# The three products of the recurrent output's norm, moved from gpsimd to the vector engine

## The chip, the core and the metric

The kernel runs on one core of one Trainium2 chip. The metric is the device time of one execution in microseconds, lower is better. TensorE (PE) multiplies matrices, the vector engine (DVE), ScalarE (ACT) and gpsimd (POOL) work elementwise; each engine runs its own list of instructions in order and waits for others at semaphores. The SyncE queue (SP) issues the transfers.

## The reference

One encoder layer is computed for two groups of 512 tokens, in fp32, D = 1024: an input product, attention with 8 heads beside a bidirectional recurrence (HGRN2) with 4 heads of 128, an output product, an MLP of 4096 and a gated embedding. What the change touches is the norm of the recurrence's output, which is gained and gated and then goes into the output product beside the attention's output:

```python
o = hgrn_direction(q, ff, v, lb_fwd) + rev(hgrn_direction(rev(q), rev(fb), rev(v), lb_bwd))
o = rmsnorm(o, out_norm.reshape(HG_HEADS, HG_VAL)).astype(hq.dtype)
return o.reshape(B, S, HG_WIDTH) * jax.nn.silu(hg)
...
mix = jnp.concatenate([a, r], axis=-1) @ w_o[i]
```

The norm takes the mean of squares of each head's 128 values.

## The kernel before

Both groups are one array of 1024 tokens, in 8 query tiles of 128 (TT = 8). Stages follow each other: input product with the recurrence, latent products, attention (about 430 to 562 us of the profile), output product, MLP, embedding gate. Matrices are multiplied in three passes of rounded (high) and remaining (low) parts (`three_passes`, L48 to L52). ScalarE makes the high parts, and low parts are differences that gpsimd or the vector engine makes.

The attention stage is one loop of 64 steps, the same on every engine: step s is query tile t = s // 8 and head h = s % 8, and each engine's list is written out step by step (`pe_attention`, `act_attention`, `pool_attention`, `dve_attention`). For a step TensorE makes the scores of 128 queries and 512 keys (L1769), the vector engine takes the row maxima (`top_neg`, L1704), ScalarE the exponentials (L1590), TensorE transposes them (L1780), vector engine and ScalarE copy the transposed tiles (`prob_t`, even heads L1711, odd heads L1597), and TensorE multiplies two heads at a time by the values (`two_heads`, L1739). Each of these waits for the one before by a semaphore.

High and low parts of queries and keys are made in the same loop, shortly before they are needed: `score_parts` says in which step. ScalarE makes the high part at the end of its step (`score_high`, L1572), gpsimd the low part (`score_low`, L1579), of 96x512 each. Step 5 of a tile makes the first half of the next tile's queries, step 1 the second half; tile 0 makes most keys of the first group, and tiles 1 to 3 those of the second at steps 4, 6 and 7. TensorE's scores of step 0 of a tile wait for the queries made in step 5 of the tile before.

The norm of the recurrent output `recur` (one 128x512 tile per query tile, in SBUF) runs beside it. At step 2 ScalarE squares it (L1602), at step 3 the vector engine sums and scales (`hgrn_mean`, L1684, L1687) and gpsimd takes the root (`hg_rstd`, L1650). At steps 4, 5 and 6 gpsimd makes three products in place, each ahead of the step's low parts (`hgrn_part`): by the root (L1631), by the gate (L1635) and by the gain (L1639). The semaphore `hg_done` counts the tiles that are ready.

The finished tiles are transposed by TensorE (`turn`, L1562): tiles 0 to 3 at step 3 of query tiles 4 to 7, the others in the output product. The vector engine's other work in the loop is, by step: at 1 the attention norm's scaling (`norm_scale`, L1677), at 2 a copy of the attention's output (`move_outputs`, L1695), which TensorE turns at step 3 (L1747), at 4 its scaling (`read_outputs`, L1664, L1666), at 6 a small mean (L1673), and from tile 4 on low parts of the transposed tiles at 5 and 7 (L1489).

```python
for s in range(STEPS):
    t, h = s // AH, s % AH
    if h in (4, 5, 6):
        hgrn_part(t, h - 4)
    ...
    for part in score_parts(s):
        score_low(pool, part)
```

Of the kernel before, what the change touches and what calls it, by code (L numbers as in the profile page):

```python
# [19 lines left out]
ALU = mybir.AluOpType  # L20
# [3 lines left out]
P = 128  # L24
# [10 lines left out]
AH = 8  # L35
HH = 4
HK = 128
# [17 lines left out]
def trunk_kernel(nc, x, p, norm_mix_pre, w_in, w_uq, w_ukv, att_out_norm, hg_lb, hg_out_norm,  # L55
                 w_o, norm_mix_post, norm_mlp_pre, w_up, w_down, norm_mlp_post, w_ple, w_ple_gate, norm_ple,
                 rope_cos, rope_sin, latent_gain, y):
    with ExitStack() as top:
# [3 lines left out]
        def sb(ctx, name, shape, dt=F32, side="left"):  # L62
            return ctx.enter_context(nc.sbuf_tensor(name, shape, dt, side=side))
# [12 lines left out]
        gain = sb(top, "gain", [P, D])  # L76
# [4 lines left out]
        recur = sb(top, "recur", [P, TT, HH, HK])  # L81
        recur_at_byte = nc.sbuf_base - 16384
        hg_vg = sb(top, "hg_vg", [P, 2, TT, SEQ])
# [5 lines left out]
        def at(name, shape, dt, offset):  # L89
            return nc.alloc_sbuf_tensor_at(name, shape, dt, offset=offset)  # L90
# [951 lines left out]
        def back_of():  # L1042
# [157 lines left out]
            def weight_of(raw):  # L1200
# [20 lines left out]
                if kind == "gate":  # L1221
# [5 lines left out]
            STEPS = TT * AH  # L1227
# [15 lines left out]
                    for n, o in ((2, hid_at + 8192), (3, x_at + 8192), (4, x_at + 24576))}  # L1243
# [17 lines left out]
                     for b in range(BLOCKS)]  # L1261
# [17 lines left out]
            hg_ssq, hg_mean, hg_rstd = (at(n, [P, TT * HH], F32, stat_at + 800 + 128 * i)  # L1279
                                        for i, n in enumerate(("hg_ssq", "hg_mean", "hg_rstd")))  # L1280
# [284 lines left out]
            def score_high(act, part):  # L1565
                raw, high_part, _ = score_slices(part)
                kind, one, two = part
                if kind == "q" and one + two >= 2:
                    act.wait_ge(s_full, (one - 1) * AH + 4 * two + 4)
                else:  # L1570
                    act.wait_ge(s_full, 2)
                act.activation(high_part, raw, ACT.Copy).then_inc(score_high_made, 1)  # L1572

            def score_low(pool, part):
# [3 lines left out]
                    pool.wait_ge(s_full, part[2] + 1)  # L1578
                pool.tensor_tensor(low_part_of, raw, high_part.bitcast(F32), ALU.subtract).then_inc(score_split, 1)  # L1579

            def act_attention(act):
                for s in range(STEPS + 3):
                    t, h = s // AH, s % AH
                    if s < STEPS:
                        act.wait_ge(top_made, s + 1)
                        if s >= 2:
                            act.wait_ge(pt_full, s - 1)
                        if h == 0 and t >= 2:
                            act.wait_ge(o_read, t - 1)
                        act.activation(prob[:, s % 2, :], ps[:, s % 2, :], ACT.Exp, bias=top_neg[:, s % 2:s % 2 + 1],  # L1590
                                       accum_out=prob_sum[:, t % 2, h:h + 1]).then_inc(p_made, 1)
                    r = s - 1
                    if r % 2 and 0 < r < STEPS:
                        act.wait_ge(pt_full, r + 1)
                        if r >= 2:
                            act.wait_ge(pv_done, r // 2)
                        act.activation(prob_t[:, 1, :, :].rearrange("p k q -> p (k q)"), ps[:, 3, :],  # L1597
                                       ACT.Copy).then_inc(pt_act, 1)
                    if h == 2 and t < TT:
                        if t:  # L1600
                            act.wait_ge(hg_summed, t)
                        act.activation(square_hg[:, :], recur[:, t, :, :].rearrange("p h v -> p (h v)"),  # L1602
                                       ACT.Square).then_inc(hg_squared, 1)
                    if h == 5 and 1 <= t < TT:
                        norm_square(act, t - 1)
                    if h == 4 and 4 <= t < 8:
                        turned(act, 0, t - 4)
                    for part in score_parts(s):
                        score_high(act, part)
                    if s in (STEPS - 4, STEPS - 2):  # L1610
                        high(act, (s - STEPS + 4) // 2)
                norm_square(act, TT - 1)
                act.wait_ge(squared6, TT)
                act.wait_ge(hg_summed, TT)

            def norm_square(act, t):
                act.wait_ge(o_read, t + 1)
                if t:
                    act.wait_ge(squared6, t)
                act.activation(square_att[:, :], att_out[:, t, :], ACT.Square, accum_out=ssq6[:, t:t + 1]).then_inc(squared6, 1)  # L1620

            def pool_attention(pool):
                def norm_root(t):
                    pool.wait_ge(mean6_made, t + 1)
                    pool.tensor_tensor(rstd6[:, t:t + 1], mean6[:, t:t + 1], minus_half[:, 0:1], ALU.pow).then_inc(rstd6_made, 1)

                def hgrn_part(t, part):
                    tile = recur[:, t, :, :]
                    if part == 0:
                        pool.wait_ge(hg_rstd_made, t + 1)  # L1630
                        pool.tensor_tensor(tile, tile, hg_rstd[:, t * HH:(t + 1) * HH].unsqueeze(2).broadcast_to([P, HH, HK]),  # L1631
                                           ALU.mult).then_inc(hg_scaled, 1)
                    if part == 1:
                        pool.wait_ge(hg_scaled, t + 1)
                        pool.tensor_tensor(tile, tile, hg_vg[:, 1, t, :].rearrange("p (h v) -> p h v", h=HH),  # L1635
                                           ALU.mult).then_inc(hg_gated, 1)
                    if part == 2:
                        pool.wait_ge(hg_gated, t + 1)
                        pool.tensor_tensor(tile, tile, gain[:, 0:HH * HK].rearrange("p (h v) -> p h v", h=HH),  # L1639
                                           ALU.mult).then_inc(hg_done, 1)  # L1640

                pool.wait_ge(gains_in, 32)
                for s in range(STEPS):
                    t, h = s // AH, s % AH
                    if h in (4, 5, 6):
                        hgrn_part(t, h - 4)
                    if h == 3:
                        cols = slice(t * HH, (t + 1) * HH)
                        pool.wait_ge(hg_mean_made, t + 1)
                        pool.tensor_tensor(hg_rstd[:, cols], hg_mean[:, cols], minus_half[:, 0:HH],  # L1650
                                           ALU.pow).then_inc(hg_rstd_made, 1)
                    if t and h == 7:
                        norm_root(t - 1)
                    for part in score_parts(s):
                        score_low(pool, part)
                low(pool, 0)
                low(pool, 1)
                norm_root(TT - 1)

            def dve_attention(dve):  # L1660
# [19 lines left out]
                def hgrn_mean(t):  # L1680
# [6 lines left out]
                    dve.tensor_scalar(hg_mean[:, cols], hg_ssq[:, cols], 1.0 / HK, EPS, ALU.mult,  # L1687
                                      ALU.add).then_inc(hg_mean_made, 1)

                def move_outputs(t):  # L1690

                    dve.wait_ge(pv_done, (t + 1) * AH // 2)
                    if t:
                        dve.wait_ge(o_turned, t)
                    dve.tensor_copy(out_t, ps[:, 4 + t % 2, :]).then_inc(o_moved, 1)  # L1695

                dve.wait_ge(gains_in, 32)
                for s in range(STEPS + 3):
                    t, h = s // AH, s % AH
                    if s < STEPS:  # L1700
                        dve.wait_ge(s_full, s + 1)
                        if s >= 2:
                            dve.wait_ge(p_made, s - 1)
                        dve.tensor_reduce(top_neg[:, s % 2:s % 2 + 1], ps[:, s % 2, :], AX.X, ALU.max,  # L1704
                                          negate=True).then_inc(top_made, 1)
                    r = s - 2
                    if r % 2 == 0 and 0 <= r < STEPS:
                        dve.wait_ge(pt_full, r + 1)
                        if r >= 2:
                            dve.wait_ge(pv_done, r // 2)  # L1710
                        dve.tensor_copy(prob_t[:, 0, :, :].rearrange("p k q -> p (k q)"), ps[:, 2, :]).then_inc(pt_dve, 1)  # L1711
                    if t and h == 2:
                        move_outputs(t - 1)
                    if t < TT:
                        if h == 3:
                            hgrn_mean(t)
                        if t and h == 4:
                            read_outputs(t - 1)
                        if t and h == 6:
                            norm_mean(t - 1)  # L1720
                        if 4 <= t < 8 and h in (5, 7):
                            low_half(dve, 0, t - 4, h // 7)
                    if t >= 2 and h == 1:
                        norm_scale(t - 2)
# [934 lines left out]
```

## Time and profile before

| | us |
|---|---|
| runs shown (3): lowest, median, highest | 1399.59, 1401.78, 1404.17 |
| the profiled execution's own time | 1404.84 |
| its span, first to last instruction | 1403.2 |
| TensorE busy in the span | 1371.2 (98%) |
| vector engine busy | 870.3 (62%) |
| ScalarE busy | 658.1 (47%) |
| gpsimd busy | 667.6 (48%) |
| mean granted clock of TensorE | 0.994 |

The profile is of one execution, and its durations belong to that one; the runs are other executions. A busy share is a mean over stages with different limits, so what holds in the attention stage is read from that stage's timelines. An idle time in a row stands in brackets, with what ended it.

### The profile page before, as it was taken

To read this page: it belongs to the slowest core of one execution; us is meant where nothing else is said; L and a number is where in the kernel's file an instruction comes from. 1 tells how busy PE (TensorE), PEld (TensorE's weight loads), DVE (VectorE), ACT (ScalarE), POOL (GpSimd) and SP (SyncE) were. 2 spreads that over 40 slices of the span, in tenths; PEclk is the share of its full clock that TensorE was granted. 3 is DMA by queue.
4 is the path that set the end of the run, shared out by engine and by line. 5 is a ranking of instruction groups with operands and counts; after the bars stand their busy time and mean duration, and the time that the engine had idled before them with its cause. 6 is when DMAs were issued, how large, how long until landed. Compare 5 with 4: busy or idle time off the path is not lost.

```text
span 1403.2 us, 19253 instructions
## 1 busy us (share of the span) xinstructions
PE 1371.2 (98%) x6900; PEld 1119.5 (80%) x6900; DVE 870.3 (62%) x1184; ACT 658.1 (47%) x1225; POOL 667.6 (48%) x532
## 2 busy tenths in 40 slices
PE   7999999999998999999999999999999999999997
PEld 5888888878855777888788888888888888878886
DVE  6125555434675777344684565656899888896374
ACT  6223233323436776445675545455454444545452
POOL 4374636346405755454577777775300443003480
PEclk9999999999999999999999999999999999999999
DMA  6221110112222000725443434335767744664252
GB/s 208 64 74 34 27 38 23 27 31 53 53 69 59 1 2 1 248 90 167 160 120 116 135 98 128 114 112 180 264 209 235 251 131 134 233 223 159 91 175 80
DMA packets 138255, 162.10 MB, mean 116 GB/s; under 512 B 16689, under 2 KB 82225, under 8 KB 138161
## 3 DMA queue, kind: packets, MB, share of 16 engines
q1 hardware_dynamic: 138160, 160.87, 36.5%
q8 instruction: 56, 0.92, 0.3%
q14 instruction: 39, 0.31, 0.1%
HBM read 139.86 MB, written 18.87 MB: 113 GB/s over the span
## 4 chain that ended last, share of the span: by engine, by line
PE 87%; DVE 5%; issue 3%; POOL 2%; ACT 1%; DMA 1%; SPq 0%; DVEq 0%; POOLq 0%; ACTq 0%
PE ps L50 24%; PE ps L52 24%; PE ps L51 24%; PE ps L921 4%; PE ps L1739 2%; PE ps L1780 2%; PE ps L1014 1%; PE ps L1562 1%; PE ps L968 1%; PE ps L953 1%; DVE op_low L2217 1%; DVE wy_low L2223 1%; PE ps L965 1%; PE ps L1011 0%; PE ps L1009 0%
## 5 line engine op out<-in xcount | busy, mean ns | idle before, releaser
L1462 POOL TENSOR_TENSOR wy_low<-w_raw,wy_high 128x512 fp32r<-128x512 f32 x107 | 159.0, 1488 | 184.6 <-ACT wy_high L1405 184.5
L50 PE MATMUL ps<-wy_high,op_high 128*128 128x512 f32 x448 | 175.2, 391 | 1.6 <-DVE wy_low L2223 1.2
L51 PE MATMUL ps<-wy_low,op_high 128*128 128x512 f32 x448 | 174.4, 389 | 0.0
L52 PE MATMUL ps<-wy_high,op_low 128*128 128x512 f32 x448 | 174.4, 389 | 0.0
L369 POOL TENSOR_TENSOR wx_low<-w_raw,wx_high 128x512 fp32r<-128x512 f32 (+1 forms) x64 | 84.6, 1328 | 144.0 <-ACT wx_high L471 144.0
L1405 ACT ACTIVATE wy_high<-w_raw 128x512 fp32r<-128x512 f32 x118 | 74.4, 631 | 154.2 <-PE ps L52 149.3
L1462 POOL TENSOR_TENSOR wy_low<-t_sum,wy_high 128x512 fp32r<-128x512 f32 x64 | 89.3, 1396 | 54.0 <-ACT wy_high L1405 54.0
L1405 ACT ACTIVATE wy_high<-w_sum 128x512 fp32r<-128x512 f32 x80 | 50.6, 632 | 119.8 <-PE ps L52 96.6
L1462 POOL TENSOR_TENSOR wy_low<-w_sum,wy_high 128x512 fp32r<-128x512 f32 x32 | 44.0, 1374 | 130.8 <-ACT wy_high L1405 130.8
L50 PE MATMUL ps<-h_high,wx_high 128*128 128x512 f32 (+1 forms) x256 | 102.7, 401 | 0.0
L50 PE MATMUL ps<-a_high,wy_high 128*128 128x512 f32 x256 | 100.1, 391 | 0.8 <-DVE hid L2134 0.8
L50 PEld LDWEIGHTS ps<-wy_high,op_high 128*128 128x128 f32 x448 | 84.1, 188 | 20.7 <-DVE wy_low L2223 2.8
L52 PE MATMUL ps<-h_high,wx_low 128*128 128x512 f32 (+1 forms) x256 | 99.8, 390 | 0.0
L51 PE MATMUL ps<-h_low,wx_high 128*128 128x512 f32 (+1 forms) x256 | 99.8, 390 | 0.0
L52 PE MATMUL ps<-a_high,wy_low 128*128 128x512 f32 x256 | 99.6, 389 | 0.0
L51 PE MATMUL ps<-a_low,wy_high 128*128 128x512 f32 x256 | 99.6, 389 | 0.0
L52 PEld LDWEIGHTS ps<-wy_high,op_low 128*128 128x128 f32 x448 | 84.1, 188 | 17.7
L51 PEld LDWEIGHTS ps<-wy_low,op_high 128*128 128x128 f32 x448 | 84.1, 188 | 17.2
L515 ACT ACTIVATE k_pick<-kk 128x512 f32<-128x512 f32 x56 | 36.0, 669 | 115.7 <-DVE kk L688 108.1
L50 PE MATMUL ps<-wy_high,a_high 128*128 128x512 f32 x224 | 88.5, 395 | 0.0
L52 PE MATMUL ps<-wy_high,a_low 128*128 128x512 f32 x224 | 87.4, 390 | 0.0
L51 PE MATMUL ps<-wy_low,a_high 128*128 128x512 f32 x224 | 87.2, 389 | 0.0
(274 smaller groups left out, 3472.6 us busy)
## 6 DMA issues: line engine op xcount, KB each, us to landing
w_raw<-in_w_down SPq DMA_DIRECT2D x127, 256.0 KB, 3.2
raw_more<-in_w_down SPq DMA_DIRECT2D x65, 256.0 KB, 3.4
w_raw<-in_w_up SPq DMA_DIRECT2D x64, 256.0 KB, 3.3
w_raw<-in_w_in SPq DMA_DIRECT2D x62, 256.0 KB, 2.8
w_raw<-in_w_o SPq DMA_DIRECT2D x32, 256.0 KB, 2.7
raw_more<-in_w_up SPq DMA_DIRECT2D x32, 256.0 KB, 3.4
w_raw<-in_w_ple_gate SPq DMA_DIRECT2D x32, 256.0 KB, 2.6
keep_h<-comb SPq DMA_DIRECT2D x26, 256.0 KB, 3.0
```

Source lines behind the costliest of these rows:

```text
L50: pe.matmul(out, stat_high, mov_high, start=start, stop=False)
L51: pe.matmul(out, stat_high, mov_low, start=False, stop=False)
L52: return pe.matmul(out, stat_low, mov_high, start=False, stop=stop)
L369: pool.tensor_tensor(out, raw, high.bitcast(F32), ALU.subtract).then_inc(w_low_made, 1)
L515: act.activation(k_pick[:, g, l % 2, :].rearrange("p (b h t) -> p b h t", h=2, t=1 << l), halves(kk, g, l, False), ACT.Copy).then_inc(k_pi ...
L921: last = pe.matmul(ps[:, 4 + g, ch * P:(ch + 1) * P], k_pick[:, g, l % 2, ch * P:(ch + 1) * P], halves(qq, g, l, True, ch, 1), start=True, ...
L953: last = pe.matmul(ps[:, (6 if g else 4) + d, i * P:(i + 1) * P], k_t[:, g, d, i, :], hg_vg[:, 0, CHUNKS * g + ch, j * HK:(j + 1) * HK], s ...
L965: pe.matmul(out, scores[:, g, ch, :], hg_vg[:, 0, CHUNKS * g + ch, j * HK:(j + 1) * HK], start=True, stop=False)
L1405: act.activation(out, tile_raw(tile), ACT.Copy).then_inc(high_made, 1)
L1462: pool.tensor_tensor(low_tile, tile_raw(tile), high_tile.bitcast(F32), ALU.subtract).then_inc(low_made, 1)
L1739: last = pe.matmul(ps[e * VD:(e + 1) * VD, 4 + t % 2, pair * P:(pair + 1) * P], v_att[:, t // QT * QT + k, head * VD:(head + 1) * VD], pro ...
L1780: last = pe.transpose(ps[:, 2 + r % 2, k * P:(k + 1) * P], prob[:, r % 2, k * P:(k + 1) * P], ident[:, :])
```

## The change

The three products go from gpsimd's list to the vector engine's, where they stand behind the step's row maxima and copy and ahead of all other work of the step. A new function gives the steps: tiles 0 to 2 are done at steps 4, 5 and 6 of the next query tile, tile 3 at steps 0, 1 and 2 of tile 4, tiles 4 to 7 at steps 4, 5 and 6 of their own tile. Roots and low parts stay where they were.

```diff
--- before.py
+++ after.py
@@ -1578,6 +1578,17 @@
                     pool.wait_ge(s_full, part[2] + 1)
                 pool.tensor_tensor(low_part_of, raw, high_part.bitcast(F32), ALU.subtract).then_inc(score_split, 1)
 
+            def recurrent_parts(step):
+
+                t, h = step // AH, step % AH
+                if t in (1, 2, 3) and h in (4, 5, 6):
+                    return [(t - 1, h - 4)]
+                if t == 4 and h in (0, 1, 2):
+                    return [(3, h)]
+                if t >= 4 and h in (4, 5, 6):
+                    return [(t, h - 4)]
+                return []
+
             def act_attention(act):
                 for s in range(STEPS + 3):
                     t, h = s // AH, s % AH
@@ -1624,26 +1635,9 @@
                     pool.wait_ge(mean6_made, t + 1)
                     pool.tensor_tensor(rstd6[:, t:t + 1], mean6[:, t:t + 1], minus_half[:, 0:1], ALU.pow).then_inc(rstd6_made, 1)
 
-                def hgrn_part(t, part):
-                    tile = recur[:, t, :, :]
-                    if part == 0:
-                        pool.wait_ge(hg_rstd_made, t + 1)
-                        pool.tensor_tensor(tile, tile, hg_rstd[:, t * HH:(t + 1) * HH].unsqueeze(2).broadcast_to([P, HH, HK]),
-                                           ALU.mult).then_inc(hg_scaled, 1)
-                    if part == 1:
-                        pool.wait_ge(hg_scaled, t + 1)
-                        pool.tensor_tensor(tile, tile, hg_vg[:, 1, t, :].rearrange("p (h v) -> p h v", h=HH),
-                                           ALU.mult).then_inc(hg_gated, 1)
-                    if part == 2:
-                        pool.wait_ge(hg_gated, t + 1)
-                        pool.tensor_tensor(tile, tile, gain[:, 0:HH * HK].rearrange("p (h v) -> p h v", h=HH),
-                                           ALU.mult).then_inc(hg_done, 1)
-
                 pool.wait_ge(gains_in, 32)
                 for s in range(STEPS):
                     t, h = s // AH, s % AH
-                    if h in (4, 5, 6):
-                        hgrn_part(t, h - 4)
                     if h == 3:
                         cols = slice(t * HH, (t + 1) * HH)
                         pool.wait_ge(hg_mean_made, t + 1)
@@ -1686,6 +1680,21 @@
                     dve.wait_ge(hg_summed, t + 1)
                     dve.tensor_scalar(hg_mean[:, cols], hg_ssq[:, cols], 1.0 / HK, EPS, ALU.mult,
                                       ALU.add).then_inc(hg_mean_made, 1)
+
+                def hgrn_part(t, part):
+                    tile = recur[:, t, :, :]
+                    if part == 0:
+                        dve.wait_ge(hg_rstd_made, t + 1)
+                        dve.tensor_tensor(tile, tile, hg_rstd[:, t * HH:(t + 1) * HH].unsqueeze(2).broadcast_to([P, HH, HK]),
+                                           ALU.mult).then_inc(hg_scaled, 1)
+                    if part == 1:
+                        dve.wait_ge(hg_scaled, t + 1)
+                        dve.tensor_tensor(tile, tile, hg_vg[:, 1, t, :].rearrange("p (h v) -> p h v", h=HH),
+                                           ALU.mult).then_inc(hg_gated, 1)
+                    if part == 2:
+                        dve.wait_ge(hg_gated, t + 1)
+                        dve.tensor_tensor(tile, tile, gain[:, 0:HH * HK].rearrange("p (h v) -> p h v", h=HH),
+                                           ALU.mult).then_inc(hg_done, 1)
 
                 def move_outputs(t):
 
@@ -1709,6 +1718,9 @@
                         if r >= 2:
                             dve.wait_ge(pv_done, r // 2)
                         dve.tensor_copy(prob_t[:, 0, :, :].rearrange("p k q -> p (k q)"), ps[:, 2, :]).then_inc(pt_dve, 1)
+                    if s < STEPS:
+                        for tile, part in recurrent_parts(s):
+                            hgrn_part(tile, part)
                     if t and h == 2:
                         move_outputs(t - 1)
                     if t < TT:
```

## Rows read from the trace of the kernel before

**Rows 1.** The page, part 1: busy time of each engine, share of the span, instructions

```profile
PE 1371.2 (98%) x6900; PEld 1119.5 (80%) x6900; DVE 870.3 (62%) x1184; ACT 658.1 (47%) x1225; POOL 667.6 (48%) x532
```

**Rows 2.** The chain of waits, 428 to 470 us: start, length in us, what

```profile
442.93 1.29 POOL recur L1635
...
463.41 1.25 POOL q_low L1579
...
464.70 0.51 PE ps L50
```

**Rows 3.** Timeline of gpsimd (POOL), tiles 0 and 1: start, length in us, line, operation

```profile
439.46 1.28 POOL L1579 TENSOR_TENSOR k_low<-k_t,k_high 96x512 fp32r<-96x512 f32 x1
...
445.40 1.25 POOL L1579 TENSOR_TENSOR q_low<-q_t,q_high 96x512 fp32r<-96x512 f32 x1
...
460.89 1.27 POOL L1579 TENSOR_TENSOR k_low<-k_t,k_high 96x512 fp32r<-96x512 f32 x1 [0.68 <-ACT k_high L1572]
...
463.36 1.29 POOL L1579 TENSOR_TENSOR q_low<-q_t,q_high 96x512 fp32r<-96x512 f32 x1
```

**Rows 4.** Timeline of ScalarE (ACT), tiles 0 and 1

```profile
440.19 0.62 ACT L1572 ACTIVATE k_high<-k_t 96x512 fp32r<-96x512 f32 x1
...
441.89 0.63 ACT L1572 ACTIVATE q_high<-q_t 96x512 fp32r<-96x512 f32 x1
...
462.64 0.62 ACT L1572 ACTIVATE q_high<-q_t 96x512 fp32r<-96x512 f32 x1
```

**Rows 5.** Timeline of TensorE (PE), 425 to 515 us

```profile
443.92 0.60 PE L1780 MATMUL ps<-ident,prob 128*128 128x128 f32 x4
446.71 0.79 PE L50 MATMUL ps<-k_high,q_high 96*128 96x512 f32 x1 [2.19 <-POOL q_low L1579]
...
453.10 0.60 PE L50 MATMUL ps<-k_high,q_high 96*128 96x512 f32 x1
...
468.16 0.48 PE L50 MATMUL ps<-k_high,q_high 96*128 96x512 f32 x1
...
479.64 0.49 PE L50 MATMUL ps<-k_high,q_high 96*128 96x512 f32 x1
```

**Rows 6.** Busy time by stretch: PE, PEld, DVE, ACT, POOL, granted clock, DMA

```profile
445.00:446.00 1.00, 0.00 (x0) 0.00 (x0) 0.00 (x0) 1.00 (x3) 1.00 (x2) 1.00 0.03 8
...
448.00:449.00 1.00, 1.00 (x9) 0.71 (x10) 0.60 (x1) 0.00 (x0) 1.00 (x1) 0.50 0.00 0
...
460.00:475.00 15.00, 14.77 (x126) 11.19 (x125) 11.04 (x20) 11.96 (x29) 11.38 (x11) 1.00 0.00 1
```

**Rows 7.** Timeline of the vector engine (DVE), 1030 to 1050 us

```profile
1030.10 0.69 DVE L2217 TENSOR_TENSOR op_low<-op_sum,op_high 128x512 fp32r<-128x512 f32 x1
1030.71 0.69 DVE L2223 TENSOR_TENSOR wy_low<-w_sum,wy_high 128x512 fp32r<-128x512 f32 x1
```

**Rows 8.** Timelines of gpsimd and the vector engine, 965 to 972 us

```profile
968.68 1.30 POOL L1462 TENSOR_TENSOR wy_low<-w_sum,wy_high 128x512 fp32r<-128x512 f32 x1 [1.90 <-ACT wy_high L1405]
971.28 1.61 POOL L1462 TENSOR_TENSOR wy_low<-w_sum,wy_high 128x512 fp32r<-128x512 f32 x1 [1.29 <-ACT wy_high L1405]
...
969.06 1.47 DVE L2194 TENSOR_TENSOR w_sum<-w_raw 128x512 f32<-128x512 f32 x1
```

**Rows 9.** Timeline of the vector engine, tile 1

```profile
459.20 0.69 DVE L1711 COPY prob_t<-ps 128x512 f32<-128x512 f32 x1 [0.41 <-PE ps L1739]
...
460.64 0.68 DVE L1704 TENSOR_REDUCE top_neg<-ps 128x1 f32<-128x512 f32 x1
```

**Rows 10.** Timelines of vector engine, TensorE and gpsimd, tile 4

```profile
500.77 0.68 DVE L1695 COPY w_raw<-ps 128x512 f32<-128x512 f32 x1
...
504.92 0.69 DVE L1711 COPY prob_t<-ps 128x512 f32<-128x512 f32 x1 [0.41 <-PE ps L1739]
...
501.61 0.60 PE L1747 MATMUL ps<-ident,w_raw 128*128 128x128 f32 x4
...
502.94 1.02 POOL L1650 TENSOR_TENSOR hg_rstd<-hg_mean,minus_half 128x4 f32<-128x4 f32 x1 [1.63 <-DVE hg_mean L1687]
```

## The prediction

> **What bounds the kernel now.** The page's first part is read first: TensorE is busy for 98% of the span [rows 1], so only time in which TensorE waits, or runs at the lower clock, can be won, and whatever makes it wait anew is lost. The change lies in the attention stage, from about 430 to 562 us. The chain of waits for that stage comes next [rows 2]. In query tile 0 it runs through gpsimd: a product of the recurrent output (L1635), low parts, then TensorE's scores. In tile 1 a product and then a low part of the queries (q_low) stand there again, with TensorE at 464.70; tiles 2 and 3 repeat tile 1 one tile later. So gpsimd's products do stand ahead of low parts for which TensorE waits. The timelines of the single engines then show by how much.
>
> **Tile 0, the wait.** Gpsimd's queue runs k_low (439.46), product, k_low, product (442.93), k_low, q_low (445.40) [rows 2, 3]. Without the products the next k_low waits for its rounded part from ScalarE, which ends at 440.19 + 0.62 = 440.81; then k_low 440.85 to 442.09, k_low to 443.33, q_low to 444.59 (its rounded part ends at 441.89 + 0.63 = 442.52) [rows 4]. It ended at 445.40 + 1.25 = 446.65: it comes 2.06 us earlier. TensorE idled 2.19 us there [rows 5], and its transposes begun at 443.92 end at 444.52, so all 2.06 count. **Gain 2.06.**
>
> **Tile 0, the clock.** In 445 to 446 TensorE does nothing; from 447 to 453 (six equal rows, of which one stands here) the granted clock is 0.50, the lower level of 1.2 GHz, and 1.00 before [rows 6]. Two steps of the loop took 453.10 - 446.71 = 6.39 us there and 468.16 - 464.70 = 3.46 at full clock in tile 2's start [rows 2, 5]: the clock cost 2.93. With the idle stretch gone TensorE works from 443.92 on as densely as in later tiles, which keep 1.00 (the stretch 460 to 475) [rows 6]. **Gain 0 to 2.93**; the value taken is below.
>
> **The price of a product on the vector engine.** Nearest are other two-input operations of the same shape, all in SBUF: 0.69 us each, and they follow each other at 1030.71 - 1030.10 = 0.61 [rows 7]. I take 0.60 to 0.61 for what is queued behind one. The Trainium skill, page "VectorE: DVE Perf Modes", section "The DRAIN you can't avoid", says that the next operation does not start until the pipe is empty; by 0.69 a product instead of 0.61 the sum below would be some 0.7 us more (nine products on the chain). The row shows the overlap, and I keep it.
>
> **Vector engine against gpsimd.** A gpsimd low part ran from 968.68 to 969.98; the vector engine's w_sum (two inputs in SBUF) started at 969.06 and took 1.47, ending 0.55 after it instead of at 969.75. The other way round the low part of 971.28 took 1.61 in place of 1.30, behind another w_sum [rows 8]. So an operation of this kind and a gpsimd operation exclude each other, and the later one waits. Each of the three products has both inputs in SBUF. The Trainium skill, "SBUF — State Buffer", section "Who interferes with whom", has this as an exclusive lock for the whole instruction; if a full 0.69 followed the release, where the row has 0.55, each collision would cost 0.14 more and the seven below 1.0 together.
>
> **Tiles 1 to 3** (products of the tile before; their roots are long made, so no new wait). In tile 1 the vector engine copies at 459.20, then reads the outputs and takes the row maximum of step 5 at 460.64 without idling [rows 9]. The first product goes in behind the copy and moves that maximum to 461.24. The exponential on ScalarE and then q_high (462.64) hang on it back to back, so q_high goes to 463.24, its end to 463.86, and q_low can start at 463.89, where it started at 463.36 [rows 3, 4]. The second product meets the k_low of 460.89, which runs until 462.13, and ends near 462.7. So the maximum of step 6 starts at 462.6, which is still early enough for its exponential (ScalarE comes to that at 463.77), the copy behind it at 463.2 and the third product at 463.8. That one holds q_low off until 464.40: TensorE's scores start at 465.7 and not at 464.70. If q_low comes first, they start at 465.2. So 0.5 to 1.0 a tile; by the replay the product is first by 0.09 us, so I take 1.0: **cost 3.0**. The vector engine's idle time (15.0 - 11.04 = 3.96 us a tile [rows 6]) does not help, since it lies at other steps.
>
> **Tile 4.** It carries tile 3's products at steps 0 to 2 and its own at 4 to 6. The one of step 2 stands before move_outputs, which ended at 500.77 + 0.68 = 501.45 for TensorE's transposes of it at 501.61 [rows 10]: a slack of 0.16, so a product's 0.6 there costs 0.5, and the one of step 1, which delays the maximum of step 2, brings it to 0.8. Its own products cost 0.7. **Cost 1.5.** Its root is a new wait of the vector engine: gpsimd has it at 502.94 + 1.02 = 503.96, and the first product is due behind the copy of 504.92, at 505.5 [rows 10]; the outputs and maxima queued behind it wait for nothing. Tiles 5 to 7 repeat this.
>
> **Tiles 5 to 7.** The first product again moves the maximum of step 5 by 0.6 and through the exponential and q_high all of it reaches TensorE. Then q_low runs first and blocks the third product by up to 0.9 us, which makes the maximum of step 7 late and TensorE's transposes wait another 0.2; the last tile has no later steps to take this up. 0.8, 0.8 and 1.1: **cost 2.7.** Later readers of the products (the transposes for the output product) come three tiles later or behind the stage, and no DMA or queue of SP is touched.
>
> **The sum.** Cost 3.0 + 1.5 + 2.7 = 7.2, between 4.4 (0.5 in three tiles, 0.5 for move_outputs, 0.6 in four tiles: no collision counts) and 9.2 (0.6 + 0.6 in seven tiles, and 0.8). After the stage TensorE goes on without idling, so the shift reaches the end whole. Against the profiled execution (span 1403.2, 1404.84 with what lies around it) it is -2.06 - 2.93 + 7.2 = +2.2, or 1407.0. But the median of the runs shown is 1401.78, 3.06 below it and about one such loss of the clock, and the runs spread over 4.58. Whether they lost the clock is not shown, so I take half, 1.5: -2.06 - 1.5 + 7.2 = **+3.6, or 1405.4 us**, 0.26%. A measurement of this kernel can tell some 0.3%, 4.2 us.
>
> **Rivals.**
> - *Slower: the clock gives nothing back* (place: 446 to 453 us). If the timed runs before never lost it, or lose it still, the gain is 2.06 alone: +5.1, 1406.9 us. It decides as soon as less than 0.9 of the 2.93 comes back. For it: the median's 3.06. Against: the profiled execution did lose it, and one timed run is as long. Chance 0.40.
> - *No collisions*: products and low parts miss each other. Cost 4.4, gain 3.6: +0.8, 1402.6. Against: the replay puts them within 0.1 us. Chance 0.12.
> - *Faster: the products fall into the vector engine's idle time*, as the 3.96 us would allow, and the clock stays up: -2.06 - 2.93, 1396.8. Against: no idle time lies between the copy of step 4 and the maximum of step 5. Chance 0.06.
> - The forecast: 0.42. That the change doesn't do what it says can be left out: the same three products, on another engine.
>
> So faster 0.06; within 0.3% 0.42 + 0.12 = 0.54; slower 0.40. The range has both cost bounds: gain 5.0 at cost 4.4 is 1401.2, gain 2.06 at cost 9.2 is 1408.9; with half a microsecond or so for the median's own uncertainty, 1400.5 to 1409.5.
>
> **What would show it.** Right: in tile 0 the scores wait for q_low by less than 0.3 us and the clock stays at 1.00 through 445 to 460; tiles 1 to 3 take 15.4 to 16.0 us each from score to score where they took 479.64 - 464.70 = 14.94 [rows 2, 5]; products of 1.0 us and more, or q_low beyond 1.5, appear in the rows; the maximum of step 5 follows a product without idling. Wrong: tiles as long as before (idle time did cover the products), a vector engine waiting for a root, or the clock at 0.50 in tile 0 or 1 after all.

## The result, and the profile after

The changed kernel takes 1405.26 us in the median of its runs, the kernel before 1402.14: a ratio of 1.0023, 95% interval 1.0016 to 1.0030, so a little slower and within 0.3%. The forecast was 1405.4. One of the 16 timed runs of the changed kernel took 2298.72 us at a mean granted clock of 0.559 and is left out of the ratio; the other 15 lie between 1402.82 and 1406.97. The profiled execution took 1404.15 us with a span of 1402.5 and a mean granted clock of 0.997.

The page of the changed kernel, part 1, answers to [rows 1]: the vector engine is 18 us busier, gpsimd 25 us less, and TensorE's busy time is 4 us lower, in an execution whose mean granted clock was 0.997 against 0.994.

```profile
PE 1367.1 (97%) x6900; PEld 1115.3 (80%) x6900; DVE 888.3 (63%) x1208; ACT 658.1 (47%) x1225; POOL 642.5 (46%) x508
```

**Tile 0.** The next two fences are the timelines of gpsimd and TensorE there, and then the busy time by stretch (columns as in [rows 6]).

```profile
441.05 1.29 POOL L1579 TENSOR_TENSOR q_low<-q_t,q_high 96x512 fp32r<-96x512 f32 x1
...
442.39 0.50 PE L50 MATMUL ps<-k_high,q_high 96*128 96x512 f32 x1 [0.21 <-POOL q_low L1579]
```

```profile
445.00:446.00 1.00, 1.00 (x8) 0.82 (x7) 0.49 (x2) 0.99 (x2) 0.15 (x1) 1.00 0.00 0
445.00:462.00 17.00, 15.86 (x132) 12.01 (x131) 12.62 (x23) 13.01 (x30) 9.72 (x9) 1.00 0.01 1
448.00:449.00 1.00, 1.00 (x8) 0.81 (x7) 1.00 (x2) 0.93 (x4) 1.00 (x1) 1.00 0.00 0
```

Counted from the stage's first row maximum, q_low starts 441.05 - 428.57 = 12.48 us in, where it was 445.40 - 430.88 = 14.52 [rows 3]. The idle stretch of 2.19 us [rows 5] has become 0.21, and the granted clock is 1.00 where it was 0.50 [rows 6].

**Tile 1.** The vector engine's timeline, with its new products (`recur`), from the copy of step 4 on:

```profile
451.84 0.69 DVE L1720 COPY prob_t<-ps 128x512 f32<-128x512 f32 x1 [0.41 <-PE ps L1751]
452.45 0.68 DVE L1688 TENSOR_TENSOR recur<-recur,hg_rstd 128x512 f32<-128x512 f32 x1
...
453.88 0.68 DVE L1713 TENSOR_REDUCE top_neg<-ps 128x1 f32<-128x512 f32 x1
454.48 0.88 DVE L1692 TENSOR_TENSOR recur<-recur,hg_vg 128x512 f32<-128x512 f32 x1
...
456.49 0.67 DVE L1696 TENSOR_TENSOR recur<-recur,gain 128x512 f32<-128x512 f32 x1
```

From copy to row maximum it was 1.44 us [rows 9] and is 453.88 - 451.84 = 2.04: one product of 0.60 has come between, without an idle moment. Gpsimd and TensorE at the end of the same tile:

```profile
453.54 1.28 POOL L1579 TENSOR_TENSOR k_low<-k_t,k_high 96x512 fp32r<-96x512 f32 x1 [1.80 <-ACT k_high L1572]
456.59 1.70 POOL L1579 TENSOR_TENSOR q_low<-q_t,q_high 96x512 fp32r<-96x512 f32 x1 [1.77 <-ACT q_high L1572]
...
458.34 0.50 PE L50 MATMUL ps<-k_high,q_high 96*128 96x512 f32 x1 [0.46 <-POOL q_low L1579]
```

The third product started 0.10 us before q_low, which took 1.70 in place of 1.29 [rows 3], and TensorE waits for it. In tile 4 the third product of tile 3 stands ahead of the copy (`w_raw`) for TensorE's transposes, and in tiles 4 to 6 another third product is itself held by a q_low:

```profile
496.63 0.86 DVE L1696 TENSOR_TENSOR recur<-recur,gain 128x512 f32<-128x512 f32 x1
497.41 0.68 DVE L1704 COPY w_raw<-ps 128x512 f32<-128x512 f32 x1
...
506.54 1.53 DVE L1696 TENSOR_TENSOR recur<-recur,gain 128x512 f32<-128x512 f32 x1
...
498.15 0.66 PE L1759 MATMUL ps<-ident,w_raw 128*128 128x128 f32 x4 [0.51 <-DVE w_raw L1704]
```

**The balance by tile.** All kernels of this study are measured alike from their timelines: "tile 0" is from the stage's first row maximum to TensorE's scores of tile 1's step 0, a tile is from its scores of step 0 to the next tile's, and the stage is from the first row maximum to the last tile's reciprocal (`prob_inv`). Times in us.

| | tile 0 | 1 | 2 | 3 | 4 | 5 | 6 | stage |
|---|---|---|---|---|---|---|---|---|
| before | 15.83 | 17.99 | 14.94 | 14.95 | 15.80 | 15.80 | 15.79 | 131.71 |
| after | 13.82 | 15.95 | 15.94 | 15.96 | 17.34 | 16.56 | 16.56 | 133.83 |

Tile 0 gains 2.01 us. Tile 1 of before holds the clock's 2.93; without it, it would be 15.06, so the change costs 0.89 there, 1.00 and 1.01 in tiles 2 and 3, 1.54 in tile 4, 0.76 and 0.77 in tiles 5 and 6, and 1.09 in the last (from its first scores to the end 20.61 before, 21.70 after): 7.06 in all. The stage is 2.12 longer, and still the profiled execution is shorter than that of before. The difference lies outside the stage: that of before began 2.31 us later (first maximum at 430.88, against 428.57), and what follows it took 0.5 us longer. Of the 2.31, some 1.6 fall into 330 to 350 us, whose busy time by stretch (before, then after) shows mean clocks of 0.83 and 0.91 (an estimate: 0.08 of 20 us).

```profile
330.00:350.00 20.00, 20.00 (x106) 17.94 (x106) 5.30 (x10) 3.97 (x7) 13.05 (x9) 0.83 0.28 77
```

```profile
330.00:350.00 20.00, 20.00 (x115) 18.01 (x115) 6.97 (x13) 5.33 (x11) 14.37 (x9) 0.91 0.25 69
```

### The profile page after: what moved, and what is told of

It is laid out like the page before. It is cut to its first block, busy times and chain, and to the rows that moved or that the text cites. A ratio compares the mean times of both kernels' runs of the same rounds, so it can differ in the third digit from the quotient of the medians.

```text
span 1402.5 us, 19253 instructions
## 1 busy us (share of the span) xinstructions
PE 1367.1 (97%) x6900; PEld 1115.3 (80%) x6900; DVE 888.3 (63%) x1208; ACT 658.1 (47%) x1225; POOL 642.5 (46%) x508
## 4 chain that ended last, share of the span: by engine, by line
PE 86%; DVE 6%; issue 3%; ACT 2%; POOL 1%; DMA 1%; SPq 0%; DVEq 0%; POOLq 0%; ACTq 0%
PE ps L50 24%; PE ps L52 24%; PE ps L51 24%; PE ps L921 4%; PE ps L1751 2%; PE ps L1014 1%; PE ps L1562 1%; PE ps L1792 1%; PE ps L968 1%; PE ps L953 1%; DVE op_low L2229 1%; DVE top_neg L1713 1%; DVE wy_low L2235 1%; PE ps L965 1%; PE ps L1011 0%
```

## The experiments

The theory: the first product, ahead of step 5's maximum, costs 0.6 a tile through the exponential and q_high; the third, which collides with q_low, costs 0.4 more; tile 0's gain comes from the products leaving gpsimd's queue ahead of the low parts, whoever makes them. The rivals: that the price lies in the number of products on the vector engine, or in the order of gpsimd's queue alone, or that idle time could take them up. Each ratio is against the kernel before, in runs on the same chip.

**One product alone on the vector engine** (edit of the changed kernel; the other two are made by gpsimd at the same steps, behind the low parts):

```diff
 # dve_attention
-    hgrn_part(tile, part)
+    if part in (0,):
+        hgrn_part(dve, tile, part)
 # pool_attention, behind the step's score_low
+for tile, part in recurrent_parts(s):
+    if part in (1, 2):
+        hgrn_part(pool, tile, part)
```

> Of the three products only the first (by the root) is on the vector engine, at the changed kernel's steps; the second and third are on gpsimd at those steps, behind the step's low parts. Theory (the first product sits ahead of step 5's row maximum, 0.6 us a tile through the exponential and q_low; collisions with gpsimd's low parts are a second, smaller term): tiles 1 to 3 last 15.5 us from score to score (before 14.94, changed 15.95), no q_low over 1.35 us, tiles 5 to 7 last 0.6 longer than before, ratio to before 1.0005 (0.9995 to 1.0015). Rival 1 (collisions are the whole cost): tiles 14.9, ratio 0.9975. Rival 2 (each of the three products costs alike, by the vector engine's busy time): tiles 15.3, ratio 0.999.

Measured: ratio 1.0018 (1.0009 to 1.0027), above the expected range. Tile 1 takes 15.54 and tiles 5 and 6 0.59 more than before: the price of the first product, as expected. Tiles 2 and 3 take 16.43 and 16.46, 0.9 us above tile 1, which neither theory had; together 1.8 us, or 0.0013, as much as the ratio is off. The next run shows why.

**All three on gpsimd, at the changed kernel's steps, behind the low parts** (edit of the changed kernel):

```diff
 # dve_attention
-    if s < STEPS:
-        for tile, part in recurrent_parts(s):
-            hgrn_part(tile, part)
 # pool_attention, behind the step's score_low
+for tile, part in recurrent_parts(s):
+    hgrn_part(pool, tile, part)
```

> All three products stay on gpsimd, at the changed kernel's steps (tiles 0 to 2 one tile later, tile 3 at the start of tile 4), behind the step's low parts. Theory: the gain of tile 0 without the vector engine's cost: q_low in tile 0 awaited for less than 0.3 us, clock 1.00 through 445 to 460, tiles 1 to 7 as before (14.9 and 15.8), ratio 0.9973 (0.9965 to 0.998). Rival (the gain of tile 0 needs the work off gpsimd, or ScalarE's rounded parts held q_low anyway): ratio 0.999 to 1.001.

Measured: ratio 0.9993 (0.9983 to 1.0004), no measurable gain. The theory's 0.9973 was missed, and the number is that of the rival. But the rival's reason is out: tile 0 takes 13.82 and tile 1 14.91, so tile 0's gain needs no vector engine. It is spent later: tiles 2 and 3 take 15.84, and tile 4 16.48. The timelines of gpsimd, the vector engine and TensorE in tile 2, and the vector engine's scaling there in the kernel before:

```profile
459.54 1.28 POOL L1604 TENSOR_TENSOR recur<-recur,gain 128x512 f32<-128x512 f32 x1
460.78 0.55 POOL L1651 TENSOR_TENSOR y_stat<-y_stat,minus_half 128x1 f32<-128x1 f32 x1
461.29 1.28 POOL L1579 TENSOR_TENSOR k_low<-k_t,k_high 96x512 fp32r<-96x512 f32 x1
...
461.36 1.75 DVE L1688 SCALAR_TENSOR_TENSOR hg_vg<-hg_vg,y_stat,gain 128x512 f32<-128x512 f32 x1 [0.20 <-POOL y_stat L1651]
463.04 0.68 DVE L1715 TENSOR_REDUCE top_neg<-ps 128x1 f32<-128x512 f32 x1
...
464.58 0.66 PE L1791 MATMUL ps<-ident,prob 128*128 128x128 f32 x4 [0.69 <-ACT prob L1616]
...
468.61 0.83 DVE L1677 SCALAR_TENSOR_TENSOR hg_vg<-hg_vg,y_stat,gain 128x512 f32<-128x512 f32 x1
```

The third product stands ahead of the attention norm's small root (`y_stat`). The root comes late, so the vector engine's scaling starts just behind the start of a k_low, is held by it and takes 1.75 us instead of the 0.82 and 0.83 of the kernel before; the row maximum queued behind it is late, and TensorE waits. In the run with one product the same scaling waits for its root and takes 1.76 in the same two places, and in the next run too.

**The order of gpsimd's queue alone** (edit of the kernel before: same engine, same tile, the product behind its step's low parts):

```diff
-if h in (4, 5, 6):
-    hgrn_part(t, h - 4)
 ...
 for part in score_parts(s):
     score_low(pool, part)
+if h in (4, 5, 6):
+    hgrn_part(t, h - 4)
```

> The kernel before with each gpsimd product behind its step's low parts in place of ahead of them; no product changes its engine or its step. Theory: in tile 0 one product (1.0 us) still stands ahead of q_low, so TensorE waits there some 1.1 us in place of 2.19; if so short a wait keeps the clock up, ratio 0.9985 (0.998 to 0.999), if the clock still falls 0.9993. Rival (order within the step is of no account): 1.000.

Measured: ratio 1.0009 (1.0000 to 1.0017), where a gain was expected. Tile 0 takes 14.81, a gain of 1.02 as expected, and the granted clock stays 1.00 in the profiled execution. Tile 1 takes 16.41, with a wait of 1.08 us for a k_low that the products now hold up, and tiles 2 and 3 15.83 and 15.86, with the late root of the run before. The gain is spent there. TensorE's two waits, in tiles 0 and 1:

```profile
443.38 0.50 PE L50 MATMUL ps<-k_high,q_high 96*128 96x512 f32 x1 [1.18 <-POOL q_low L1579]
448.32 0.50 PE L50 MATMUL ps<-k_high,q_high 96*128 96x512 f32 x1 [1.08 <-POOL k_low L1579]
```

**The third product one step later** (edit of the changed kernel, tiles 1 to 7):

```diff
-if t in (1, 2, 3) and h in (4, 5, 6):
-    return [(t - 1, h - 4)]
+if t in (1, 2, 3) and h in (4, 5, 7):
+    return [(t - 1, (4, 5, 7).index(h))]
 ...
-if t >= 4 and h in (4, 5, 6):
-    return [(t, h - 4)]
+if t >= 4 and h in (4, 5, 7):
+    return [(t, (4, 5, 7).index(h))]
```

> The changed kernel with the third product at step 7 in place of step 6 (tiles 0 to 2 and 4 to 7). Theory: the third product no longer meets q_low (q_low 1.3 us, no third product over 1.0), so tiles 1 to 3 last 15.5 to 15.6 us in place of 15.95 and tiles 5 to 7 last 0.6 longer than before in place of 0.77; ratio to before 1.0010 (1.0003 to 1.0016). Rival 1 (collisions are the whole cost): ratio 0.9985 or less. Rival 2 (busy time of the vector engine): no change from the changed kernel, 1.0023.

Measured: ratio 1.0013 (1.0004 to 1.0023); tiles 1 to 3 15.53, 15.51 and 15.50, tiles 5 and 6 16.40. So the collision with q_low is worth 0.42 to 0.46 us in each of tiles 1 to 3 and 0.16 in tiles 5 and 6; tile 4 stays at 17.35. Gpsimd's q_low and the waits of TensorE in the stage (line, what it waited for: us in total, times, longest):

```profile
458.04 1.27 POOL L1579 TENSOR_TENSOR q_low<-q_t,q_high 96x512 fp32r<-96x512 f32 x1 [1.78 <-ACT q_high L1572]
```

```profile
PE ps L50 <- POOL q_low L1579: 0.2, 1, 0.2
```

In the changed kernel the same row of the waits is:

```profile
PE ps L50 <- POOL q_low L1579: 1.6, 4, 0.5
```

**All on the vector engine, where it idles** (edit of the changed kernel: the first two products at the tile's own step 7, the third at the next step):

```diff
+if h == 7 and t < TT:
+    return [(t, 0), (t, 1)]
+if h == 0 and t:
+    return [(t - 1, 2)]
 ...
-if s < STEPS:
-    for tile, part in recurrent_parts(s):
-        hgrn_part(tile, part)
+for tile, part in recurrent_parts(s):
+    hgrn_part(tile, part)
```

> All products on the vector engine, but the first two of each tile at step 7 of its own query tile and the third at step 0 of the next one, where the vector engine idled for 1.15 and 0.51 us in the kernel before. Theory (the price of a product hangs on whether its step's chain runs through the vector engine): tiles 1 to 3 last 15.0 to 15.3 us (changed kernel 15.95), no q_low over 1.35, tiles 5 to 7 0.3 longer than before (step 7 has a low part there), ratio to before 1.0000 (0.999 to 1.001). Rival (a product costs its time wherever it stands): tiles 15.9, ratio 1.0023.

Measured: ratio 1.0043 (1.0026 to 1.0060), the slowest of all, where 1.0000 was expected. The timelines of gpsimd, the vector engine and TensorE in tile 0, and the granted clock behind them:

```profile
442.17 1.29 POOL L1579 TENSOR_TENSOR k_low<-k_t,k_high 96x512 fp32r<-96x512 f32 x1
443.75 1.38 POOL L1579 TENSOR_TENSOR k_low<-k_t,k_high 96x512 fp32r<-96x512 f32 x1 [0.30 <-ACT k_high L1572]
...
442.26 1.75 DVE L1686 TENSOR_TENSOR recur<-recur,hg_rstd 128x512 f32<-128x512 f32 x1
444.04 1.65 DVE L1690 TENSOR_TENSOR recur<-recur,hg_vg 128x512 f32<-128x512 f32 x1
445.61 0.68 DVE L1711 TENSOR_REDUCE top_neg<-ps 128x1 f32<-128x512 f32 x1
...
447.15 0.66 PE L1789 MATMUL ps<-ident,prob 128*128 128x128 f32 x4 [1.61 <-ACT prob L1599]
```

```profile
450.00:452.00 2.00, 2.00 (x9) 1.76 (x8) 1.29 (x2) 0.96 (x3) 0.76 (x1) 0.50 0.00 0
```

Both products wait out a k_low and take 1.75 and 1.65 us, where an undisturbed one takes 0.68. The row maximum queued behind them is late, TensorE idles 1.61 us, and the clock then falls to its lower level; tile 1, measured from 442.26 on and so with this wait in it, takes 18.32. At the stage's end the pair meets gpsimd's weight low parts (the products take 1.29 and 1.64 us), TensorE waits 2.61 us for the copy behind them, and the clock falls a second time, to 0.50 in 562 to 564. These two places make the run slow: tile 1 costs 18.32 - 15.06 = 3.26 us, the last tile 2.53. In between the placement is cheaper than the changed kernel's: tiles 2 and 3 take 0.59 more than before (there 1.00 and 1.01), and tiles 5 and 6, near the 0.3 expected, 0.20 and 0.23 more (there 0.76 and 0.77). In these gpsimd's q_low ends just as the pair begins (523.99 in tile 5) and only the small root stands beside it (1.00 us in place of 0.55), and each product takes 0.69 or 0.70:

```profile
523.84 0.70 DVE L1686 TENSOR_TENSOR recur<-recur,hg_rstd 128x512 f32<-128x512 f32 x1
524.57 0.69 DVE L1690 TENSOR_TENSOR recur<-recur,hg_vg 128x512 f32<-128x512 f32 x1
```

So the vector engine's idle time took the products up for the most part where gpsimd made no low part, and not where it did. Whether a spreading of the pair over two steps would do better was not tried.

**All on gpsimd, where it idles** (edit of the kernel before: tiles 0 to 3 one query tile later at steps 1, 2 and 3, tiles 4 to 7 unchanged):

```diff
-if h in (4, 5, 6):
+if t >= 4 and h in (4, 5, 6):
     hgrn_part(t, h - 4)
 ...
 for part in score_parts(s):
     score_low(pool, part)
+if 1 <= t <= 4 and h in (1, 2, 3):
+    hgrn_part(t - 1, h - 1)
```

> All products on gpsimd; those of tiles 0 to 3 at steps 1, 2 and 3 of the next query tile, where gpsimd idles (behind the step's low part or root), those of tiles 4 to 7 as in the kernel before. Theory (the run with the products late on gpsimd lost 0.9 us in each of tiles 2 and 3 because its third product stood ahead of the attention norm's root, so that the vector engine's norm_scale came late and met a k_low): tiles 1 to 3 last 14.9 us, norm_scale 0.85 us at most, the stage from the first row maximum to the last read_outputs 126.7 us (before 131.71, 129.08 in that run), ratio to before 0.9976 (0.9967 to 0.9985). Rival (products on gpsimd cost their time wherever they stand, by low parts that come late): tiles 2 and 3 still 15.5 or more, ratio 0.999.

Measured: ratio 0.9978 (0.9968 to 0.9988), as expected. Tile 0 takes 13.81, tiles 1 to 3 15.09, 15.04 and 15.06, tiles 4 to 6 15.80, 15.81 and 15.79: the whole gain of tile 0, and at most 0.11 us of price in any tile. The clock in 445 to 462 is 1.00, and the scaling that met a k_low in the runs before takes 0.74 in tile 2.

**The same, with ScalarE's square of the attention's norm behind the high parts of step 5:**

```diff
-if h == 5 and 1 <= t < TT:
-    norm_square(act, t - 1)
 ...
 for part in score_parts(s):
     score_high(act, part)
+if h == 5 and 1 <= t < TT:
+    norm_square(act, t - 1)
```

> The run with the products in gpsimd's idle steps, and beside that ScalarE's square of the attention output (0.61 us) behind the rounded part of the queries at step 5, not ahead of it. Theory (TensorE's last wait of a tile is for q_low, which hangs on ScalarE's queue): 0.3 us less in each of 7 tiles, tiles 1 to 3 14.6, ratio to before 0.9960 (0.995 to 0.997). Rival (the wait is for the exponential of step 6, which ScalarE reaches no earlier): tiles 14.9, ratio as without it, 0.9976.

Measured: ratio 0.9961 (0.9948 to 0.9974), faster than both kernels. ScalarE's timeline of tile 1, first of the run before, then of this one:

```profile
456.44 0.62 ACT L1620 ACTIVATE square_att<-hg_vg 128x512 f32<-128x512 f32 x1
...
457.05 0.62 ACT L1572 ACTIVATE q_high<-q_t 96x512 fp32r<-96x512 f32 x1
```

```profile
454.50 0.62 ACT L1572 ACTIVATE q_high<-q_t 96x512 fp32r<-96x512 f32 x1
455.02 0.62 ACT L1620 ACTIVATE square_att<-hg_vg 128x512 f32<-128x512 f32 x1
```

The square no longer stands between the exponential of step 5 and q_high. Tiles 1 to 6 take 14.78, 14.75, 14.78, 15.51, 15.50 and 15.50, each some 0.3 us less, as expected; the last tile, which makes no next tile's queries, gains 0.02. This is the path on which the first product costs 0.6: shortening it gains, lengthening it loses.

| | median | ratio | tile 0 | 1 | 2 | 3 | 4 | 5 | 6 | stage |
|---|---|---|---|---|---|---|---|---|---|---|
| first product alone | 1404.81 | 1.0018 | 13.82 | 15.54 | 16.43 | 16.46 | 16.82 | 16.39 | 16.38 | 132.72 |
| all on gpsimd, same steps | 1401.24 | 0.9993 | 13.82 | 14.91 | 15.84 | 15.84 | 16.48 | 15.79 | 15.78 | 129.08 |
| order alone | 1402.70 | 1.0009 | 14.81 | 16.41 | 15.83 | 15.86 | 15.79 | 15.81 | 15.81 | 130.93 |
| third product at step 7 | 1403.91 | 1.0013 | 13.83 | 15.53 | 15.51 | 15.50 | 17.35 | 16.40 | 16.40 | 131.92 |
| vector engine, steps 7 and 0 | 1408.24 | 1.0043 | 13.83 | 18.32 | 15.53 | 15.54 | 16.39 | 16.00 | 16.02 | 134.77 |
| gpsimd, steps 1 to 3 | 1398.29 | 0.9978 | 13.81 | 15.09 | 15.04 | 15.06 | 15.80 | 15.81 | 15.79 | 127.01 |
| and the square later | 1395.75 | 0.9961 | 13.81 | 14.78 | 14.75 | 14.78 | 15.51 | 15.50 | 15.50 | 125.22 |

Beside the first four the kernel before had a median of 1401.90, beside the last three one of 1401.37.

## Why the prediction was right, step by step

**Tile 0, the wait:** forecast 2.06, measured 2.01. TensorE's remaining wait for q_low is 0.21, under the 0.3 named.

**Tile 0, the clock:** it stays 1.00, as forecast. How much of the 2.93 the timed runs had lost before can only be subtracted: without the clock the tiles give 7.06 - 2.01 = +5.05 us, and the medians differ by 1405.26 - 1402.14 = 3.12, so about 1.9 came back where 1.5 was taken. That assumes that all other stages ran alike, and the stretch 330 to 350 shows that they don't from one execution to the next. The same subtraction in the six other runs whose stage kept 1.00 gives between 1.0 (first product alone, all on gpsimd at the same steps) and 2.1 (square later). The mean granted clocks of the timed runs give 1.0: 0.9960 in the 52 of the kernel before beside the experiments, 0.9967 in the 15 of the changed kernel, and the difference over 1402 us of span is some 1.0 us of clock, of all stages. So 1 to 2 us came back (an estimate); what each timed run lost in this stage is not recorded, so the split stays open. The half that the prediction took was a choice between two bounds and no reading of a row; that it falls into this range is luck.

**A product on the vector engine:** 452.45 - 451.84 = 0.61 behind the copy, as in [rows 7]. The Trainium skill, page "VectorE: DVE Perf Modes", section "The DRAIN you can't avoid", lets the next operation start only when the pipe is empty, and adds that one that is not held starts earlier. The next start 0.6 after one of 0.69 in the rows of both kernels agrees with the addition, and the measurement decides.

**Vector engine against gpsimd:** the second product of tile 1 ended at 455.36, 0.54 after the k_low that ended at 454.82, the value of [rows 8]. The Trainium skill, page "SBUF — State Buffer", section "Who interferes with whom", describes an exclusive lock on ports that the two engines share, under which the later one blocks fully. The waiting is there, but the loser finishes sooner than by a full 0.69 after the release. Forecast were rows of 1.0 us and more for a product (measured 1.53, the third product in tiles 4 to 6) or beyond 1.5 for q_low (measured 1.70).

**Tiles 1 to 3:** forecast 1.0 each, measured 0.89, 1.00 and 1.01. Its two parts were tested alone: the first product 0.5 to 0.6 (15.54 and 15.50 to 15.53, against 14.94 to 15.06), the third's collision 0.42 to 0.46. The replay put the third product 0.09 ahead of q_low; it was 0.10.

**Tile 4:** forecast 1.5, measured 1.54. That the copy for the transposes was late is seen in the rows (0.51 us of waiting); its two parts were not run apart, and with the third product one step later the tile is no shorter (17.35).

**Tiles 5 to 7:** forecast 0.8, 0.8 and 1.1, measured 0.76, 0.77 and 1.09. For tiles 5 and 6 both parts hold: 0.59 for the first product alone, and 0.16 less with the third one step later. For the last tile only the sum is right: there the first product alone cost 0.27 (20.88 - 20.61, from its first scores to the end), not 0.6; no next tile's queries hang on its maximum. With the third at step 7 the three cost 0.79 there; how the rest divides was not tested. The root that had become a new wait of the vector engine was never waited for.

**The sum:** cost 7.2 forecast and 7.06 measured; +3.6 forecast against the median shown, +3.1 measured. That 1405.4 and 1405.26 agree so closely is in part chance: the median of before rose by 0.36 with more runs, and the shift was 0.5 smaller. Of the rivals, "no collisions" (+0.8) is out by the rows, which show them. "The clock gives nothing back" (+5.1) is not out by the tiles of one execution; the medians' +3.1 and the 1 to 2 us above speak against it, and the lower end lies close to the 0.9 at which it would decide. "The products fall into idle time" is out for this change: the maximum of step 5 follows a product without idling.

What the prediction did not see is that the gain of tile 0 was to be had without the vector engine. It weighed the move as it stood, and the run with gpsimd at steps 1 to 3 shows that the products can stay on gpsimd, one query tile later, and keep all of the gain; the change of engine only cost.

## What to carry to other kernels

When work stands in the way, ask first for a step at which its own engine idles, before giving it to an engine that does it faster: here three products of 1.04 to 1.28 us on gpsimd at free steps cost at most 0.11 us a tile, and one of 0.6 us on the vector engine, ahead of a maximum that the next tile's queries hang on, cost 0.5 to 0.6. Idle time of the vector engine took up the products, which have both inputs in SBUF, for the most part where gpsimd made no low part, and not where it did, so read the two timelines side by side. And look at the small operations queued behind what is moved: a root of 0.55 us, made late by a product ahead of it, cost 0.9 us in each of two tiles.

## What the runs showed of the hardware that was not expected

- A very small operation can be held as long as a large one: with the products on gpsimd at steps 1 to 3, the vector engine's 128x4 mean took 1.01 us beside a gpsimd product from 451.80 to 453.08, and 0.17 in the changed kernel with gpsimd idle. A row maximum, which reads PSUM, kept 0.68 beside the product before it.

```profile
450.68 1.04 POOL L1631 TENSOR_TENSOR recur<-recur,hg_rstd 128x512 f32<-128x512 f32 x1
451.80 1.28 POOL L1635 TENSOR_TENSOR recur<-recur,hg_vg 128x512 f32<-128x512 f32 x1
...
450.78 0.68 DVE L1706 TENSOR_REDUCE top_neg<-ps 128x1 f32<-128x512 f32 x1
...
452.09 1.01 DVE L1689 TENSOR_SCALAR hg_mean<-hg_ssq 128x4 f32<-128x4 f32 x1
```

- Waits of TensorE that differ little had very different ends. In the profiled executions the granted clock fell to the lower level for some microseconds behind an idle time of 1.61 us (products at steps 7 and 0) and of 2.19 us (before); behind one of 1.18 us (order alone) it stayed at 1.00, though 1.08 us of waiting followed in the next tile. What decides it was not tested.
- The spread of the runs goes with the clock: of the 35 runs of the kernel before beside the first four experiments, the 8 with a mean granted clock of 0.995 have a span of 1401.2 us in the mean, the 5 with 0.998 one of 1398.8. That is 2.4 us, beside an effect of the change of 3.1.
